# Where two tiles are combined, and when four panels run, between an expert stage and an attention stage

**Profile.** One profiled execution on the slowest core, in us unless ns is written; L12 is line 12 of the kernel. 1 busy time (PEld: TensorE's weight loads), 2 busy tenths in 40 slices (PEclk: granted clock), 3 DMA queues, 4 the chain that ended last, 5 costly groups with the idle time before them and its releaser, 6 DMA issues.

```text
span 2694.7 us, 35690 instructions
## 1 busy us (share of the span) xinstructions
PE 2296.3 (85%) x13982; PEld 1607.6 (60%) x13982; DVE 1057.0 (39%) x1643; ACT 717.5 (27%) x968; POOL 195.0 (7%) x339
## 2 busy tenths in 40 slices
PE   8999689989999589999849888888469869888885
PEld 7888478889888488887843333333365633333332
DVE  5555545555555455563551100110567531100111
ACT  4334433333344333342111001000335311001000
POOL 1001000000001000000001111111000001111110
PEclk9999789999999699999959999999788979999998
DMA  9775128747755067742269999999530279999996
GB/s 337 255 235 170 52 88 284 255 156 250 258 181 174 11 225 257 243 136 96 60 235 386 403 407 409 407 408 412 196 112 1 76 307 398 409 412 410 416 415 259
DMA packets 243209, 686.93 MB, mean 255 GB/s; under 512 B 29530, under 2 KB 168810, under 8 KB 188944
## 3 DMA queue, kind: packets, MB, share of 16 engines
q1 hardware_dynamic: 213584, 642.82, 64.0%
q10 hardware_dynamic: 15856, 22.24, 2.5%
q0 software_dynamic: 13648, 20.16, 2.4%
HBM read 682.70 MB, written 21.07 MB: 261 GB/s over the span
## 4 chain that ended last, share of the span: by engine, by line
PE 52%; DMA 21%; issue 12%; DVE 8%; ACT 2%; DVEq 2%; POOLq 1%; ACTq 1%; POOL 1%; SPq 0%
DMA expert_ahead<-in_w 15%; PE ps L692 13%; PE ps L693 13%; PE ps L694 13%; PE ps L1042 5%; DMA expert_rows<-work,row_of_slot_col 2%; DMA raw<-in_w 2%; PE ps L706 2%; PE ps L733 2%; DVE w_lo L1729 1%; PE ps L1060 1%; DMA router_rows<-work 1%; PE ps L1192 1%; PE ps L1207 1%; ACT w_hi L1249 1%
## 5 line engine op out<-in xcount | busy, mean ns | idle before, releaser
L1729 DVE TENSOR_TENSOR w_lo<-raw,w_hi 128x2048 fp32r<-128x2048 f32 x180 | 411.5, 2290 | 413.3 <-ACT w_hi L1249 413.1
L1249 ACT CAST w_hi<-raw 128x2048 fp32r<-128x2048 f32 x180 | 342.4, 1905 | 443.9 <-PE ps L694 421.3
L692 PE MATMUL ps<-t_hi,w_hi 128*128 128x256 f32 (+1 forms) x1568 | 455.6, 291 | 4.7 <-DVE w_lo L1729 4.6
L693 PE MATMUL ps<-t_lo,w_hi 128*128 128x256 f32 (+1 forms) x1568 | 453.7, 289 | 0.0
L694 PE MATMUL ps<-t_hi,w_lo 128*128 128x256 f32 (+1 forms) x1568 | 451.1, 288 | 0.0
L2368 DVE COPY work<-ps 128x512 f32<-128x512 f32 x64 | 44.3, 692 | 825.0 <-PE ps L1060 825.0
L692 PE MATMUL ps<-w_hi,t_hi 128*128 128x256 f32 (+1 forms) x1088 | 350.9, 322 | 16.5 <-DVE t_lo L1729 12.2
L693 PE MATMUL ps<-w_lo,t_hi 128*128 128x256 f32 (+1 forms) x1088 | 351.5, 323 | 0.0
L694 PE MATMUL ps<-w_hi,t_lo 128*128 128x256 f32 (+1 forms) x1088 | 351.4, 323 | 0.0
L1042 PE MATMUL ps<-raw,work 128*64 128x512 f32 x512 | 254.0, 647 | 68.9 <-DMA raw<-in_w 56.4
L692 PEld LDWEIGHTS ps<-t_hi,w_hi 128*128 128x128 f32 x1568 | 296.4, 189 | 24.5 <-issue 13.5
(11 more groups left out here) (340 smaller groups left out, 2485.7 us busy)
## 6 DMA issues: line engine op xcount, KB each, us to landing
expert_ahead<-in_w SPq DMA_DIRECT2D x188, 1024.0 KB, 27.1
raw<-in_w SPq DMA_DIRECT2D x128, 1024.0 KB
work<-in_w SPq DMA_DIRECT2D x60, 1024.0 KB, 27.3
work<-in_w_mod SPq DMA_DIRECT2D x32, 1536.0 KB, 6.5
raw<-in_ffn_w_gate SPq DMA_DIRECT2D x44, 1024.0 KB, 8.8
raw<-in_ffn_w_up SPq DMA_DIRECT2D x44, 1024.0 KB, 9.8
raw<-in_ffn_w_down SPq DMA_DIRECT2D x44, 1024.0 KB, 5.0
raw<-in_w_in SPq DMA_DIRECT2D x18, 1024.0 KB, 5.3
```

Of the source, the lines that this page charges most:

```text
L692: pe.matmul(dst, a[0], b[0], start=start, stop=False)
L693: pe.matmul(dst, a[0], b[1], start=False, stop=False)
L1249: act.copy(slot(j)[0], src).then_inc(w_hi_ready, 1)
L1729: return dve.tensor_tensor(dst, src, hi.bitcast(F32), ALU.subtract)
```

**Timings so far.**

| what | value |
|---|---|
| median of 3 runs | 2698.47 us (2697.34 to 2700.31) |
| the profiled execution's own time | 2696.59 us |
| its span | 2694.7 us |
| granted TensorE clock, mean of the span | 0.923 |
| PE, DVE, ACT, POOL busy | 2296.3, 1057.0, 717.5, 195.0 us |
| the stretch around the change | about 1908 to 2018 us of the span |

**Computes.**

```python
f = hier_moe(jnp.concatenate([hl2, hc2], axis=0), *moe_args)   # 32 experts, top 2 of each row
xl = xl + g2_l * f[:B * L].reshape(B, L, D)                    # tiles 0, 1
xc = xc + g2_c * f[B * L:].reshape(B, Lc, D)                   # tiles 2, 3
...
hl = modulate(rms_norm_2(xl, norm_mix_g[layer]), sh1_l, sc1_l)
hc = modulate(rms_norm_2(xc, norm_mix_g[layer]), sh1_c, sc1_c)
yl, yc = window_attention(hl, hc, w_qkv, q_g, k_g, sink, w_o, not last)
# within it: q from hl alone (1024 columns), k and v from hl and hc (512 columns)
ql = apply_axial_rope(rms_norm_2(hl @ w_qkv[:, :Q_DIM], q_g), cos, sin) * scale
```

**Patch.** Tiles 2 and 3 are combined on GpSimd: ScalarE weighs both expert rows of these tiles (one activation more each), and GpSimd does an add, a product and an add. VectorE goes from the statistics of the first stream straight to its low halves, then splits panels p+1 and p+2, then does the statistics of the second stream, splits panel p+3, and forms the low halves of the second stream. TensorE runs the four query panels first and the second stream's transposes behind them. ScalarE casts panel p+2 before it squares the context tiles, and panel p+3 before it evicts the second stream. Two semaphores of the layer norm elsewhere are merged into one, to make room for the new one.

```diff
@@ TensorE: odd()
                 mm.then_inc(panel_done, 1)
-                norm_T(10, 1)
                 for q in range(1, 4):
                     rows_product(p + q, hT4, 2, lambda t: ps[:, 2 * t + q // 2, (q % 2) * 256:(q % 2) * 256 + 256])
+                norm_T(10, 1)
                 pe.wait_ge(hT_lo, BANK0[11])
@@ ScalarE: moe()
                 def weigh_first(t):
                     act.wait_ge(yg_landed[t], 16 * (m + 1))
-                    y1 = yg[t][:, 0, :]
+                    y1, y2 = yg[t][:, 0, :], yg[t][:, 1, :]
+                    if t >= 2:
+                        act.activation(y2, y2, ACT.Copy, scale=gates[:, 1, t:t + 1])
                     act.activation(y1, y1, ACT.Copy, scale=gates[:, 0, t:t + 1]).then_inc(y1_ready, 1)

                 def square_combined(t):
-                    act.wait_ge(combined, t + 1)
+                    if t < 2:
+                        act.wait_ge(combined, t + 1)
+                    else:
+                        act.wait_ge(context_combined, t - 1)
                     return square(10, xres[:, t, :], 0, D, t)
...
                     split(G0["odd"] + 1)
+                    split(G0["odd"] + 2)
                     square_combined(2)
                     square_combined(3).then_inc(sums_ready, 1)
                     root(STEP[10, 1], 2, 2)
@@ ScalarE: odd()
                 spread_rows(1, 2, g_rows, (0,), gate_landed)
+                split(p + 3)
                 evict(10, 1)
-                split(p + 2)
                 act.wait_ge(row_ready, TILE0[11])
                 load(w(R3 + 3072, 512), consts("window"), dftl_landed)
-                split(p + 3)
                 split(p + 4)
                 split(p + 5)
                 act.wait_ge(panel_done, p + 4)
@@ VectorE: moe()
                     stats(0)
-                    combine(2)
                     hT_rest(10, 0)
                     split(G0["odd"] + 1)
-                    combine(3)
+                    split(G0["odd"] + 2)
                     stats(1)
                 dve.drain().then_inc(x_ready, 1)
@@ VectorE: odd()
                 p = G0["odd"]
+                split(p + 3)
                 hT_rest(10, 1)
-                split(p + 2)
-                for x in (3, 4, 5, 6, 7):
+                for x in (4, 5, 6, 7):
                     split(p + x)
@@ GpSimd: moe()
+                if m == 0:
+                    pool.wait_ge(gate_landed, GATE[1])
+                    for t in (2, 3):
+                        y1, y2 = yg[t][:, 0, :], yg[t][:, 1, :]
+                        pool.wait_ge(y1_ready, t + 1)
+                        pool.tensor_tensor(y1, y1, y2, ALU.add)
+                        pool.drain()
+                        pool.tensor_tensor(y1, y1, g_rows[:, 1, :], ALU.mult)
+                        pool.drain()
+                        pool.tensor_tensor(xres[:, t, :], xres[:, t, :], y1, ALU.add)
+                        pool.drain().then_inc(context_combined, 1)
```

More of the change, by code:

```diff
@@ L381, in build @@
         ln_sums_ready = sem("mean_then_variance_ready")
-        xsq_ready = sem("centred_square_ready")
+        ln_part_ready = sem("centred_square_then_ln_ready")
         lnstd_ready = sem("ln_std_ready")
-        ln_ready = sem("ln_ready")
         pooled_ready = sem("pooled_ready")
@@ L458, in build @@
         combined = sem("tile_combined")
+        context_combined = sem("context_tile_combined")
         out_stored = sem("out_stored")
@@ L857, in variance @@
                 def variance():
-                    pe.wait_ge(xsq_ready, l + 1)
+                    pe.wait_ge(ln_part_ready, 2 * l + 1)
                     for c in range(2):
@@ L887, in attended_T @@
                     if qt == 0:
-                        pe.wait_ge(ln_ready, l + 1)
+                        pe.wait_ge(ln_part_ready, 2 * l + 2)
                     else:
@@ L1446, in mix1 @@
                     if i == 4:
-                        act.wait_ge(ln_ready, l + 1)
+                        act.wait_ge(ln_part_ready, 2 * l + 2)
                         for c in range(2):
@@ L1713, in _ @@
             for t in range(2):
-                act.wait_ge(combined, 4 + t + 1)
+                act.wait_ge(combined, 2 + t + 1)
                 act.dma_start(out[0, t * P:(t + 1) * P, :], xres[:, t, :]).then_inc(out_stored, 16)
@@ L2000, in centre @@
                     dve.drain()
-                    dve.tensor_tensor(sig, conv_acc, conv_acc, ALU.mult).then_inc(xsq_ready, 1)
+                    dve.tensor_tensor(sig, conv_acc, conv_acc, ALU.mult).then_inc(ln_part_ready, 1)
                 def normalise():
@@ L2010, in normalise @@
                     dve.tensor_tensor(conv_acc, conv_acc, sig[:, 1, :].unsqueeze(1).to_broadcast([P, 2, 256]),
-                                      ALU.mult).then_inc(ln_ready, 1)
+                                      ALU.mult).then_inc(ln_part_ready, 1)
                 dve.wait_ge(lame_ready, l + 1)
```

**Predicted.** The prediction took the chain through TensorE's panels, to the end of p+4, as the bound. It added 2 us for a later p+4 and 1.5 us for a lower clock to 2698.5, giving 2702 us, between 2698 and 2706.

**After the run.** The edit hardly moved the run time (+0.29%).

The changed kernel took 2703.51 us in the median of 9 runs, the kernel before 2697.78 us in 9 runs beside it. The ratio is 1.0029, with a 95% interval of 1.0017 to 1.004: slower by about 7.8 us (0.0029 x 2698), by the interval 4.6 to 10.8 us. The ratio is that of the means, which differ by 7.7 us; the medians differ by 5.7 us, since two of the nine executions of the changed kernel took 2712 us. The two profiled executions have spans of 2694.7 and 2700.2 us.

The account below looks back on a forecast made before the run.

Parts of the forecast that it names:

- The stage ends a fixed time after panel p+4: TensorE's panels: the split of panel p+7 waits for the end of p+4, and VectorE's query norm stands behind that split.
- The transposes, low halves and the split of p+4 come into the open behind the query panels: Ahead of p+4: transposes to last low half 10.2 us, then VectorE's split 2.3 us; TensorE stands about 7 us.
- the sum: The prediction's addition for the whole kernel: 2698.5 + 2 + 1.5 = 2702 us.
- Panel p+4 starts some 2 us later for that reason: TensorE: query panels end near 1960.9 or 1960.2, second stream at 1970.4, p+4 starts near 1972.7 instead of about 1970.5.
- 1.5 us for a lower clock behind the standing: TensorE after standing about 7 us: a stretch behind waits had a granted clock of 0.67, priced at 1.5 us.
- GpSimd may take up to about 4 us an operation before panel p+3 waits: GpSimd's six context-tile operations: each may take up to about 4 us, over three times VectorE's 1.23, before p+3 waits.

**Why the prediction had the right side and a part of the reason.**

**The main cause.** The change made the kernel slower by about 7.8 us (ratio 1.0029, 1.0017 to 1.004) because its two parts meet. GpSimd's operations on the context tiles, 2.34 to 2.72 us each, hold up VectorE's small operations on the first stream's statistics, which took 8.75 us instead of 2.04 and delayed the first query panel, p. In the new order on TensorE nothing takes that delay up: behind the query panels come the second stream's transposes, its low halves and the split of panel p+4, one after the other, 11.55 us between the last query panel and p+4 with the delay or without it. Each part alone costs nothing that shows in the time: with the new order and VectorE combining, the ratio was 1.0002 (0.9993 to 1.0011); with GpSimd combining and the old order, VectorE held as long as with both, 0.9998 (0.9989 to 1.0007). With both parts, but GpSimd's operations cut to 64 of 1024 columns, VectorE's statistics took 2.04 us and the ratio was again 1.0002 (0.9993 to 1.0011).

That the old order takes the delay up is shown by its time; how, only in part. In its profiled execution 3.3 of the 6.7 us went into two waits of TensorE that the new order does not have. Most of the rest came from TensorE itself: panel p took 10.23 us at a mean granted clock of 0.83 and the second stream's transposes 3.84 us at 1.00, in the kernel before 11.53 us at 0.70 and 5.39 us at 0.69. The transposes stood behind a wait of 1.00 us and not 2.95; why panel p's clock was higher stays open.

Point by point; the prediction was 2702 us (2698 to 2706), and 2703.51 us was measured. Times are counted from the first cast behind the expert stage, ScalarE's split of panel p:

- *The stage ends a fixed time after panel p+4, whose end lets the cast of panel p+7 go.* Right: that cast came 80.7 us behind the first cast instead of 71.9, and from it to the first products of the attention (TensorE's line L1182) it took 35.3 us, before 35.7.
- *The transposes, low halves and the split of p+4 come into the open behind the query panels, and TensorE stands for about 7 us.* Right: it stood 7.82 us. With p+4 split ahead of the low halves it stood 5.52 us, so the split was worth 2.3 us of it, as the sum had it.
- *Panel p+4 starts some 2 us later for that reason.* Too much for what was seen: with the order alone it started 60.7 us behind the first cast, before 60.3, so 0.4 us, where the sum had 62.5. Half of the gap lies behind the query panels: the sum gave the transposes and low halves 10.2 us, from transposes that took 5.39 us behind a wait; straight behind three panels at the full clock they took 3.73 us, and from the last query panel to p+4 it was 11.55 instead of 12.5 us. The other half is panel p, which ended at 31.6 us, before 33.2 (the sum's end of the query panels stands for 32.5): it ran at a mean granted clock of 0.83, before 0.70. Four kernels of this comparison had 0.82 to 0.83 for that panel, the one profiled execution of the kernel before 0.70, and no run shows whether that belongs to the order. With a panel p as long as in the kernel before, p+4 would have started near 62.3 us (an estimate, 33.2 + 17.55 + 11.55), the 2 us of the sum.
- *1.5 us for a lower clock behind the standing.* Somewhat low: panel p+4 took 13.70 us at a mean granted clock of 0.84, before 11.56 us at 1.00, so 2.1 us.
- *GpSimd may take up to about 4 us an operation before panel p+3 waits.* This is the step that failed. GpSimd was well within it, about 2.35 us, and panel p+3 never waited. But the step priced GpSimd only by when its result is needed. It left out that its operations slow VectorE, whose statistics were the next thing on the path, by 6.7 us. Added to the two terms above, as the order alone has them (0.4 + 1.9), this gives 9.0 us against 8.8 us measured to the cast of panel p+7.

That the time fell into the range is luck. The 3.5 us that the sum added were for the order and the clock behind it, and the order alone cost 0.0002 x 2697 or 0.5 us in the whole (by its interval, from 1.9 us saved to 3.0 us lost). The loss came from a term that the sum does not have.

Ends of VectorE's long operations fall on ends of GpSimd's within 0.04 us in three cases (1925.36 beside 1925.34 us, for one). The Trainium skill says in "SBUF — State Buffer", section "Who interferes with whom", that VectorE and GpSimd share a pair of ports which one of them holds for a whole instruction; that a VectorE instruction with two SBUF inputs contends with a GpSimd instruction that reads SBUF; and that one with at most one SBUF input, outside its two-port modes, does not. The traces agree for the product and the subtractions of two SBUF operands, which were held (0.16 to 1.94 us, and a pair of subtractions 0.76 to 3.49 us in the run where GpSimd started later), and for the operation that reads PSUM, which was not (0.98 to 1.00 us). But the product is only 1.8 of the 6.7 us. The other 4.9 us are on the variance, the correction and the diagonals (0.17 to 0.94, 0.17 to 2.18 and 0.60 to 2.76 us), each a `tensor_scalar` with one SBUF tensor. The rule covers these only if they ran in a two-port mode, and no row shows the mode. So that GpSimd's operations hold VectorE is shown, by the run in which they were cut short; that it is the ports is argued.

The run in which GpSimd waited for the first stream's diagonals was meant to take the hold away, and moved it to the low halves instead: VectorE lost 7.1 us there and the ratio stayed at 1.0023 (1.0014 to 1.0033). A start of GpSimd's work behind the low halves was not tried.

Of the 8.8 us at the cast of panel p+7, 7.1 us are left at the end of the attention in the two profiled executions (217.8 us behind the first cast instead of 210.6). With GpSimd's operations cut to 64 columns it was 210.8 us, so there the hold accounts for them; the granted clock from 2018 to 2115 us was 0.90 in the changed kernel and 0.91 in the other two. These are single executions, and with the order alone that clock was 0.80, so smaller differences at this point are not resolved.

**What to carry to other kernels.**

Work given to GpSimd is not off VectorE's path because its result is needed late: price also what it does to VectorE while it runs, and look for VectorE operations from SBUF to SBUF, however small, on the critical path in that time. Here products, subtractions and `tensor_scalar` operations were held, a reciprocal and an operation that reads PSUM were not. A wait of TensorE can be slack for what stands ahead of it; once a new order has filled the wait, a delay ahead of it can count in full, so two changes that are neutral alone can cost several microseconds together. And where a range is hit, ask whether the terms of the sum were: here the largest was not among them.

**What the runs showed of the hardware.**

- An operation of VectorE over 128x2 elements, 0.16 us alone, took 1.94 us beside a GpSimd operation over 128x1024 and ended with it. The cost here is not a share of the slower operation's work but what is left of the other engine's. The reciprocal in the same chain took 0.17 us inside a GpSimd operation (1923.17 us, GpSimd busy from 1922.99 to 1925.34). A second product over 128x2 that began 0.05 us ahead of GpSimd's next operation also took 0.16 us.
- Twelve such operations of GpSimd in two executions took 2.34 to 2.72 us, VectorE's products and sums of the same shape 1.22 to 1.23 us; over 64 columns GpSimd took 0.32 us in five operations and 0.70 us in the first. That one, and the longest of the twelve, 2.72 us, began while VectorE was in its last combination (1923.72 to 1924.95 us and 1919.42 to 1920.65 us). That points to a hold in both directions.
- After standing 7.8 us TensorE ran panel p+4 at a mean granted clock of 0.84 to 0.86 in four kernels, for 13.5 to 13.7 us; where it came to that panel without a wait, at 1.00 for 11.4 to 11.6 us. The shorter wait did not keep the clock up: behind 5.52 us it was 0.81, for 14.25 us.
